# Rotary operands of two heads turned together onto the two halves of the partitions, with their score products side by side

### What is the reference?

```python
q_m = (rms_norm(cq, g_q_a[l]) @ w_q_b[l]).reshape(b, s, H_MLA, QK_HEAD)      # 8 heads x 192
kv = (rms_norm(ckv, g_kv_a[l]) @ w_kv_b[l]).reshape(b, s, H_MLA, QK_NOPE + V_MLA)
k_nope, v_m = kv[..., :QK_NOPE], kv[..., QK_NOPE:]
k_m = jnp.concatenate([k_nope, jnp.broadcast_to(k_pe[:, :, None, :], (b, s, H_MLA, QK_ROPE))], axis=-1)
q_m = rope_tail(rms_norm(q_m, g_q_mla[l]), cos, sin)
k_m = rope_tail(rms_norm(k_m, g_k_mla[l]), cos, sin)
# latent_attention:
logits = jnp.einsum('bqhd,bkhd->bhqk', q_blk, k).astype(jnp.float32) * scale   # over 128 + 64 dims
p = jax.nn.softmax(logits, axis=-1).astype(v.dtype)
return jnp.einsum('bhqk,bkhd->bqhd', p, v)
```

### What was edited?

Both heads' rotary operands are staged in neighbouring columns (head 0 in columns 0 to 63, head 1 in 64 to 127), so that four transposes of 128 columns turn them together onto the two halves of the partitions, in place of eight transposes of 64. One copy of 128 partitions replaces two of 64. The scores of both heads are then formed in one loop: the two rotary products, on partitions 0 to 63 and 64 to 127, follow one another and open the sums, and the two plain products close them. Scoring waits for both heads' operands, and staging of a pair waits once for the turning of the pair before.

```diff
 # TensorE, turn_mla
                     for j in range(4):
-                        pe.transpose(psum[:, 4 * s, j * P:(j + 1) * P], staged[:, s, j, :], ident[:, :])
-                    for j in range(4):
-                        last = pe.transpose(psum[0:64, 4 * s + 3, j * P:(j + 1) * P],
-                                            staged[:, s, 4 + j // 2, (j % 2) * 64:(j % 2) * 64 + 64], ident[:, :])
+                        last = pe.transpose(psum[:, 4 * s, j * P:(j + 1) * P], staged[:, s, j, :], ident[:, :])
+                    if s:
+                        for j in range(4):
+                            last = pe.transpose(psum[:, 3, j * P:(j + 1) * P], staged[:, j // 2, 4 + j % 2, :], ident[:, :])
                     last.then_inc(head_turned, 1)
 # TensorE, score_mla
                 for s in range(2):
                     pe.wait_ge(head_taken, pl.at("head", ahead + s + 1))
                     if ahead:
                         pe.wait_ge(head_exp, pl.at("head", ahead + s - 1))
-                    for a in range(TT):
-                        to = psum[:, 4 * s + 2, a * SEQ:(a + 1) * SEQ]
-                        pe.matmul(to, stT[:, s, 0, a * P:(a + 1) * P], stT[:, s, 0, SEQ:2 * SEQ], start=True, stop=False)
-                        last = pe.matmul(to, turned[0:64, s, a * P:(a + 1) * P], turned[0:64, s, SEQ:2 * SEQ], start=False, stop=True)
-                    last.then_inc(head_scored, 1)
+                for a in range(TT):
+                    to = [psum[:, 4 * s + 2, a * SEQ:(a + 1) * SEQ] for s in range(2)]
+                    for s in range(2):
+                        part = slice(64 * s, 64 * s + 64)
+                        pe.matmul(to[s], turned[part, 0, a * P:(a + 1) * P], turned[part, 0, SEQ:2 * SEQ], start=True, stop=False)
+                    for s in range(2):
+                        last = pe.matmul(to[s], stT[:, s, 0, a * P:(a + 1) * P], stT[:, s, 0, SEQ:2 * SEQ], start=False, stop=True)
+                        if a:
+                            last.then_inc(head_scored, 1)
 # ScalarE, begin_mla
-                    act.activation(stT[:, s, 0, SEQ:2 * SEQ], psum[:, 4 * s, SEQ:2 * SEQ], ACT.Identity, scale=col("g_k_mla"))
-                    act.activation(turned[0:64, s, :], psum[0:64, 4 * s + 3, :], ACT.Copy).then_inc(head_taken, 1)
+                    last = act.activation(stT[:, s, 0, SEQ:2 * SEQ], psum[:, 4 * s, SEQ:2 * SEQ], ACT.Identity, scale=col("g_k_mla"))
+                    if s:
+                        last = act.activation(turned[:, 0, :], psum[:, 3, :], ACT.Copy)
+                    last.then_inc(head_taken, 1)
 # VectorE, stage_mla
-                    if h >= 2:
-                        dve.wait_ge(head_turned, HD + h - 1)
+                    if s == 0 and h:
+                        dve.wait_ge(head_turned, HD + h)
...
-                    dve.tensor_tensor(staged[:, s, 4, :].rearrange("p (a n) -> p a n", a=TT),
-                                      q_pe[:, :, h:h + 1, :].rearrange("p a h n -> p a (h n)"),
+                    part = slice(64 * s, 64 * s + 64)
+                    dve.tensor_tensor(staged[:, 0, 4:6, part], q_pe[:, :, h:h + 1, :].rearrange("p a h n -> p a (h n)"),
                                       hq.to_broadcast([P, TT, 64]), ALU.mult)
-                    dve.tensor_tensor(staged[:, s, 5, :].rearrange("p (a n) -> p a n", a=TT), k_pe[:, :, :],
-                                      hk.to_broadcast([P, TT, 64]), ALU.mult).then_inc(head_staged, 1)
+                    dve.tensor_tensor(staged[:, 1, 4:6, part], k_pe[:, :, :], hk.to_broadcast([P, TT, 64]),
+                                      ALU.mult).then_inc(head_staged, 1)
```

### Where does the old version spend its time?

One profiled execution on the slowest core, in us unless ns is written; L12 is line 12 of the kernel. 1 busy time (PEld: TensorE's weight loads), 2 busy tenths in 40 slices (PEclk: granted clock), 3 DMA queues, 4 the chain that ended last, 5 costly groups with the idle time before them and its releaser, 6 DMA issues.

```text
span 2332.9 us, 26429 instructions
## 1 busy us (share of the span) xinstructions
PE 2160.8 (93%) x9742; PEld 1746.0 (75%) x9742; DVE 1547.9 (66%) x1684; ACT 995.3 (43%) x1270; POOL 158.9 (7%) x215
## 2 busy tenths in 40 slices
PE   3689998668889999999999999999999999999997
PEld 2567886546767888888888888887787877888886
DVE  5876887665877765545555556488778788865554
ACT  5225544533344344333444455444344444444443
POOL 2000002110000000000000004330202000000000
PEclk9899998879999999999999999999999999999999
DMA  9995994325978876557666556655455555557653
GB/s 325 346 354 172 394 341 139 118 63 205 341 253 271 278 248 189 180 190 204 193 190 191 186 199 210 188 172 172 152 146 162 176 176 172 188 181 237 187 184 131
DMA packets 223264, 490.21 MB, mean 210 GB/s; under 512 B 15322, under 2 KB 17728, under 8 KB 221872
## 3 DMA queue, kind: packets, MB, share of 16 engines
q1 hardware_dynamic: 218080, 467.20, 61.5%
q0 software_dynamic: 4112, 17.16, 2.4%
q10 hardware_dynamic: 960, 4.35, 0.5%
HBM read 482.35 MB, written 6.29 MB: 209 GB/s over the span
## 4 chain that ended last, share of the span: by engine, by line
PE 78%; DVE 10%; DMA 6%; ACT 3%; issue 2%; POOL 1%; ACTq 0%; DVEq 0%; SPq 0%; POOLq 0%
PE psum L545 71%; DMA ring<-in_w_ada 3%; DVE w_lo L1716 2%; DVE acc L1736 2%; ACT w_hi L1130 1%; DMA raw<-in_w_gate 1%; DVE acc_b L1736 1%; PE psum L677 1%; PE psum L868 1%; DMA raw<-in_w_out 1%; PE psum L502 1%; PE psum L908 1%; POOL head_stats L2690 1%; PE psum L772 1%; PE psum L771 1%
## 5 line engine op out<-in xcount | busy, mean ns | idle before, releaser
L1716 DVE TENSOR_TENSOR w_lo<-raw,w_hi 128x1024 fp32r<-128x1024 f32 (+1 forms) x698 | 854.8, 1231 | 613.1 <-ACT w_hi L1130 603.1
L1130 ACT ACTIVATE w_hi<-raw 128x1024 fp32r<-128x1024 f32 (+1 forms) x698 | 735.3, 1056 | 1120.1 <-PE psum L545 883.7
L545 PE MATMUL psum<-w_hi,x_hi 128*128 128x512 f32 (+1 forms) x2048 | 816.2, 399 | 51.4 <-DVE w_lo L1716 51.4
L545 PE MATMUL psum<-w_lo,x_hi 128*128 128x512 f32 (+1 forms) x2048 | 802.1, 392 | 0.0
L545 PE MATMUL psum<-w_hi,x_lo 128*128 128x512 f32 (+1 forms) x2048 | 802.0, 392 | 0.0
L545 PEld LDWEIGHTS psum<-w_hi,x_hi 128*128 128x128 f32 x2048 | 389.0, 190 | 147.3 <-DVE w_lo L1716 46.1
L545 PEld LDWEIGHTS psum<-w_lo,x_hi 128*128 128x128 f32 x2048 | 388.7, 190 | 82.0
L545 PEld LDWEIGHTS psum<-w_hi,x_lo 128*128 128x128 f32 x2048 | 389.4, 190 | 77.8 <-issue 1.0
L545 PE MATMUL psum<-w_hi,f_hi 128*128 128x512 f32 x352 | 140.2, 398 | 0.0
L545 PE MATMUL psum<-w_lo,f_hi 128*128 128x512 f32 x352 | 139.5, 396 | 0.0
L545 PE MATMUL psum<-w_hi,f_lo 128*128 128x512 f32 x352 | 139.5, 396 | 0.0
(11 more groups left out here) (362 smaller groups left out, 1740.7 us busy)
## 6 DMA issues: line engine op xcount, KB each, us to landing
raw<-in_w_in SPq DMA_DIRECT2D x264, 512.0 KB, 4.2
ring<-in_w_ada SPq DMA_DIRECT2D x144, 512.0 KB, 6.4
raw<-in_w_gate SPq DMA_DIRECT2D x88, 512.0 KB, 3.8
raw<-in_w_up SPq DMA_DIRECT2D x88, 512.0 KB, 4.4
raw<-in_w_down SPq DMA_DIRECT2D x88, 512.0 KB, 3.7
raw<-in_w_out SPq DMA_DIRECT2D x64, 512.0 KB, 4.2
raw<-in_w_ada SPq DMA_DIRECT2D x48, 512.0 KB, 4.6
raw<-in_w_branch SPq DMA_DIRECT2D x48, 512.0 KB, 4.1
```

Source lines behind the costliest of these rows:

```text
L545: last = pe.matmul(pair(b)[:, a, 0:width], x[:, k, cut], w[:, s, kk, 0:width], start=(u == 0 and kk == 0 and n == 0), stop=(u == units - 1 ...
L1130: act.activation(w_hi[:, s, :, 0:width], raw[:, r, :, 0:width], ACT.Copy).then_inc(hi_ready, 1)
L1716: dve.tensor_tensor(w_lo[:, s, :, 0:width], raw[:, r, :, 0:width], w_hi[:, s, :, 0:width].bitcast(F32), ALU.subtract).then_inc(raw_used, 1)
```

### How fast was the old version?

| what | value |
|---|---|
| median of three runs | 2339.68 us (2335.15 to 2344.18) |
| the profiled execution | 2334.58 us, span 2332.9 us |
| PE busy | 2160.8 us, 93% of the span |
| DVE busy | 1547.9 us, 66% |
| ACT busy | 995.3 us, 43% |
| share of line 545 (streamed products) in the chain that ended last | 71% |

### What was predicted before the run?

TensorE was taken to carry most of the latent-attention stage's chain of waits. Rotary products 6.4 us plus transposes 1.8 less copies 2.9 gave 5.3 us saved, taken as 4 for engine order: 2336 us, range 2329 to 2343.

### What happened to the run time?

The edit hardly moved the run time (-0.39%).

The changed kernel takes 2327.43 us (median of 8 runs, 2322.61 to 2331.55); the kernel before, run beside it, 2335.47 us. The ratio is 0.9961, 95% interval 0.9948 to 0.9974, or 9.1 us less, with 6.1 to 12.1 us inside the interval.

A forecast was written before the change was run, and what follows sets the result against it.

The forecast's parts named there:

- The rest of the kernel is untouched, TensorE carries the stage: Latent-attention stage, about 490 to 558 us into the span: TensorE carries most of the chain; some 2270 us elsewhere stay untouched.
- Rotary products on two halves of the partitions run beside each other, two for the price of one: Score loop: two rotary products take about 1.0 us instead of 2.3 at half clock, 0.63 instead of 1.26 at full.
- A pair of heads' scoring saves 1.26 us at full clock: Scores of the three pairs of heads other than the second: 1.26 us saved each, within 6.4 us over all four.
- Transposes save 1.8 us, later starts cost 2.9 us: Ahead of scoring: four of 16 transposes per pair go, saving 1.8 us; two more 0.36 us copies cost up to 2.9 us.
- The second pair is scored at half clock either way; saving 2.6 us: Second pair's scores, in the slow stretch: two pairs of rotary products at half clock save 2.6 us.
- the tails: Clock cases beside the sum: slow stretch gone, about 2329 us; half clock through third and fourth pairs, about 2352 us.
- The longer gap before each scoring may keep the clock low: Third and fourth pairs: clock stays at 0.51, nearly doubling some 20 us of matmuls, about 2352 us; slower by over 0.5%: 0.07.

### Why the prediction named the saving but missed its size

The prediction was 2336 us, about 4 us less than the 2339.68 us that stood for the kernel before; measured were 2327.43 us, 9.1 us less than the kernel before run beside it. In the trace the latent-attention stage shrank from 62.8 to 55.2 us, 7.6 us. The main cause is the change's own saving on TensorE, 4.7 us at full clock: scoring two heads side by side, with like products next to each other, saves 6.4 us over the four pairs of heads, three weighings get by with 0.15 us less each, and later starts, less the transposes saved, cost 2.2 us. The other 2.9 us are TensorE's clock: in the kernel before a stretch of 14 us at half clock covered the second pair's scores and the weighing behind them; in the changed kernel it ends within the scores, and a shorter one comes in the fourth pair's. That leaves 1.5 us of the 9.1 us, outside the stage and inside the interval of 6.1 to 12.1 us.

That the clock carries such a share is shown by filling: the unchanged kernel, with useless matmuls in TensorE's idle gaps, ran its second pair's scores at full clock, its stage took 55.7 us in place of 62.8 us and the kernel 0.9960 of its time, as much of a gain as the change. The changed kernel filled alike took 0.9943, and its stage 53.4 us, of which 2.4 us were lost as its first pair's scores happened to run mostly at half clock; without them the two filled stages differ by 4.7 us, as the sum above has it.

- "The rest of the kernel is untouched, TensorE carries the stage." Right as far as the traces tell, with the stage itself somewhat shorter than taken (489.4 to 552.2 us, not to 558): of the span's 6.8 us, 7.6 us are made in the stage and 0.8 us is given back outside it. In a second pair of executions the stages differed by 7.7 us again and the spans by 12.2 us, so what lies outside varies from one execution to the next.
- "Rotary products on two halves of the partitions run beside each other, two for the price of one." Right: two take 0.63 us at full clock together, and 1.16 us at half clock, where 1.0 us was estimated.
- "A pair of heads' scoring saves 1.26 us at full clock." Too small: 5.09 us became 3.46 us, 1.6 us less. The plain products fell too, from 0.63 to 0.53 us each, since two now follow each other. The prediction took 0.63 us for what a product costs; by an estimate from these rows it is about 0.43 us plus about 0.2 us for a change between 64-row and 128-row products. With the new order but both rotary operands on one half of the partitions, two rotary products took 1.10 us at full clock, near 0.86 + 0.2 and not 1.26; at half clock any two of a kind took 2.00 us where two in alternation took 2.30. The before kernel changed kind at every product, four times per row block; the changed one does it twice. The Trainium skill, TensorEngine Tiling (Array Packing), Key Properties, says that changing the tiling mode drains TensorE; these rows agree.
- "Transposes save 1.8 us, later starts cost 2.9 us." The transposes did save 1.8 us; the later starts cost 4.0 us, which leaves 2.2 us lost and not 1.1. From the end of the weighing to the next scores the rounds took 4.52 and 4.43 us where 3.90 us stood, the first start came 1.0 us later, and the second pair's was even. Besides the two copies, the time between the last copy and the scores grew from 0.04 to 0.34 and 0.25 us in the third and fourth pairs. With scoring at 6.4 us and the weighings at 0.45 us the sum at full clock is 4.7 us, near the 4 us forecast, but by terms that partly cancelled: that nearness is luck.
- "The second pair is scored at half clock either way; saving 2.6 us." This step failed. The sum took the clock as given and left its change to the tails: 2329 us if the slow stretch went, 2352 us if it spread. In fact these scores went from 8.94 to 5.05 us and the weighing behind them from 5.34 to 3.17 us, 6.1 us in all. About 1.8 us of that is the scores' and weighing's own and 4.3 us the clock; 1.6 us was given back in the fourth pair, whose scores now fall to 0.67 of the clock, and 0.2 us won in the last weighing. So the clock, put at nothing, was worth 2.9 us.
- "The longer gap before each scoring may keep the clock low." The danger was real. With the changed kernel's waits and turning, and only the products set apart again, the clock stood at 0.68 over the stage instead of 0.87, the stage took 76.2 us and the kernel 2348.94 us, 11 us more than the kernel before. So the later starts with alternating products lose, and the new order with side-by-side products behind the same starts wins. In that kernel the clock fell from full to half in the midst of scoring, with TensorE busy 7.80 of 7.80 us, behind an idle wait of 2.68 us; in the kernel before, the same alternation behind a wait of 1.71 us kept the full clock. The Trainium skill, TensorE: Matmul & The Clock Gate, Part 1, lays the clock to how busy TensorE has been; that it rose when the gaps were filled agrees. Why it fell in some scorings and not in others behind like waits stays open. That denser products shorten the slow stretches is read from kernels that differ only in product order; which property of the order counts was not tried alone.
- The base was uncertain too. The 2339.68 us was the median of three executions; with five more beside the changed kernel the median of the same kernel was 2335.47 us, and its executions ranged from 2332.57 to 2344.18 us. The range was laid around the first; moved down by the 4.2 us between the two medians it would have held 2327.43 us, so the miss of the range is the base and the clock's term together.

### What carries over to other kernels?

Where TensorE waits in short gaps, read the granted clock of the stretch behind each gap before pricing a change: a change that makes the work behind a gap denser, or fills the gap, can win by the clock as well as by the work that it removes (here 2.9 us beside 4.7 us), and one that only delays the start can lose twice. Group matmuls by how many rows they use, and lay 64-row operands of two independent products on the two halves of the partitions: both the sharing and the fewer changes of kind pay. Count the extra wait for the second operand against it.

### What did the runs show of the hardware that was not expected?

- By an estimate, an fp32 product of 256 columns behind one of its kind takes 0.43 us at full clock and 0.85 us at half clock; a change between 64-row and 128-row products adds 0.20 and 0.30 us (worked out from 0.63 and 1.15 us for one in alternation, 1.06 and 2.00 us for two of a kind).
- The granted clock can fall to half in mid-work: 0.60 over 7.80 us of scores in which TensorE was busy for all 7.80, behind an idle wait of 2.68 us.
- The pattern of slow stretches often repeats: two executions of the kernel before gave 0.83 over 62.80 us each, two of the changed kernel 0.87 over 55.20 and 55.10 us. It need not: with filling only behind them, the same first scores took 5.85 us, at 0.56 of the clock, in place of 3.46 us.
- Useless products in idle gaps can pay: 45 of them won 0.4% of the kernel's time, in a stage that is 2.7% of its span.
